# Moving the transposes of the modulation rows ahead of a stage's second weight unit

### Which function is being tuned?

```python
def first_block(x, ...):
    for i in range(2):
        x = x + 0.5 * swiglu(rmsnorm(x, ffn_norm[i, 0]), ffn_w_in[i, 0], ffn_w_out[i, 0])
        h = rmsnorm(x, mix_norm[i])
        if i == 0:
            x = x + chunked_sgu(h, ...)      # spatial gating, h @ a_w_in first
        else:
            x = x + pool_mixer(h, ...)       # pooling, h @ b_w_in first
        x = x + 0.5 * swiglu(rmsnorm(x, ffn_norm[i, 1]), ffn_w_in[i, 1], ffn_w_out[i, 1])
    return rmsnorm(x, final_norm)

def second_block(x, c, ...):
    mod = silu(c) @ w_ada + b_ada            # six groups of 1024: shift, gain, gate, twice
    sh1, sc1, gt1, sh2, sc2, gt2 = split(mod, 6)
    h = rms_norm(x, g_pre_mix) * (1.0 + sc1) + sh1
    ...
```

### What does the change do?

The two transposes of `turn` are issued ahead of the second weight unit's matmuls instead of behind them in the feed-forward and in the spatial gate's input projection. In the pooling's projection they are issued within the second unit, between the second and the third of its four banks. Nothing else changes: the same instructions are issued, and ScalarE's and VectorE's programs keep their order.

```diff
@@ dense_down (the pooling's projection)
                     m = down_unit_by_parts(K, (high_place(K, (u - 1) % HIGHS), ring.part(unit[0])),
                                            lambda kk: (high[:, 2 * u - 2 + kk, :], low[:, 2 * u - 2 + kk, :]),
-                                           False, u == count - 1, banks.full if u == count - 1 else None)
+                                           False, u == count - 1, banks.full if u == count - 1 else None,
+                                           lambda: part.turn(pe) if u == 1 and norm is not None and part is not None else None)
                 m.then_inc(ring.used[unit[0]], 1)
                 if u == 0 and norm is not None:
                     norm.sum_squares(pe, squares)
-                if u == 1 and norm is not None and part is not None:
-                    part.turn(pe)
@@ 
-def down_unit_by_parts(K, weights, moving, first, last, full=None):
+def down_unit_by_parts(K, weights, moving, first, last, full=None, between=lambda: None):
 
     for b in range(4):
+        if b == 2:
+            between()
         for kk in range(2):
@@ dense_up (the spatial gate's input projection)
                 m.then_inc(banks.full[at[0]], 1)
-                if j == 1 and part is not None:
+                if j == 0 and part is not None:
                     part.turn(pe)
@@ feed_forward
             first_unit(K, pe, ring.slot(gate[0]), K.ps[gate_bank[0]], norm, squares).then_inc(banks.full[gate_bank[0]], 1)
-            up_parts(0, up, up_bank, 3, 2)
             if part is not None:
                 part.turn(pe)
+            up_parts(0, up, up_bank, 3, 2)
```

### What did one profiled run look like?

One profiled execution on the slowest core, in us unless ns is written; L12 is line 12 of the kernel. 1 busy time (PEld: TensorE's weight loads), 2 busy tenths in 40 slices (PEclk: granted clock), 3 DMA queues, 4 the chain that ended last, 5 costly groups with the idle time before them and its releaser, 6 DMA issues. The chain is left out here.

```text
span 2903.6 us, 44456 instructions
## 1 busy us (share of the span) xinstructions
PE 2665.9 (92%) x18118; PEld 2048.9 (71%) x18119; DVE 1382.8 (48%) x1899; ACT 909.0 (31%) x1050; POOL 7.6 (0%) x12
## 2 busy tenths in 40 slices
PE   6999799999989989769999999999999789887998
PEld 6999789989979978644444444444444488776988
DVE  4645556566457647534244222221212448254883
ACT  3325335344325422401111211121212352123662
POOL 0000000000000000000000000000000000000000
PEclk8999899999999999859999999999999899898999
DMA  6674535656464640169979999999989533332452
GB/s 210 213 241 141 210 127 185 239 166 235 156 231 153 224 162 15 44 245 409 420 315 419 419 419 419 420 420 420 420 344 400 199 100 118 136 139 87 136 197 73
DMA packets 259037, 698.92 MB, mean 241 GB/s; under 512 B 18529, under 2 KB 177836, under 8 KB 209612
## 3 DMA queue, kind: packets, MB, share of 16 engines
q1 hardware_dynamic: 258594, 697.17, 63.4%
q10 hardware_dynamic: 330, 0.10, 0.0%
HBM read 696.18 MB, written 1.05 MB: 240 GB/s over the span
## 5 line engine op out<-in xcount | busy, mean ns | idle before, releaser
L831 PE MATMUL bank<-h_high,weight_parts 128*128 128x256 f32 x4352 | 781.4, 282 | 16.2 <-DVE weight_parts L819 16.0
L831 PEld LDWEIGHTS bank<-h_high,weight_parts 128*128 128x128 f32 x4352 | 673.3, 189 | 19.9 <-issue 16.3
L819 DVE TENSOR_TENSOR weight_parts<-weight_slots,weight_parts 128x2048 fp32r<-128x2048 f32 x208 | 473.3, 2288 | 251.9 <-ACT weight_parts L813 251.3
L2775 PE MATMUL bank<-weight_slots,item_x 128*64 128x512 f32 x2176 | 499.1, 607 | 22.0 <-DMA weight_slots<-in_w_mlp 22.0
L813 ACT ACTIVATE weight_parts<-weight_slots 128x2048 fp32r<-128x2048 f32 x208 | 394.4, 1911 | 385.1 <-DMA weight_slots<-in_ffn_w_in 113.0
L831 PE MATMUL bank<-h_part,weight_parts 128*128 128x256 f32 x1680 | 474.4, 282 | 0.0
L2775 PEld LDWEIGHTS bank<-weight_slots,item_x 128*64 128x64 f32 x2176 | 152.4, 139 | 315.9 <-issue 290.1
L2950 DVE TENSOR_TENSOR expert_sum_then_keys<-bank,expert_sum_then_keys 128x512 f32<-128x512 f32 x136 | 84.5, 684 | 495.1 <-PE bank L2819 495.1
L831 PEld LDWEIGHTS bank<-h_part,weight_parts 128*128 128x128 f32 x1680 | 317.1, 189 | 0.1
L831 PE MATMUL bank<-hidden_high,weight_parts 128*128 (+1 forms) x1760 | 307.8, 279 | 5.2 <-DVE weight_parts L819 5.2
L831 PEld LDWEIGHTS bank<-hidden_high,weight_parts 128*128 128x128 f32 x1760 | 269.8, 190 | 5.5 <-issue 5.5
(11 more groups left out here) (561 smaller groups left out, 2777.6 us busy)
## 6 DMA issues: line engine op xcount, KB each, us to landing
weight_slots<-in_w_mlp SPq DMA_DIRECT2D x384, 1024.0 KB, 17.3
weight_slots<-in_ffn_w_in SPq DMA_DIRECT2D x88, 1024.0 KB, 5.1
weight_slots<-in_ffn_w_out SPq DMA_DIRECT2D x44, 1024.0 KB, 7.1
weight_slots<-in_ffn_w_up SPq DMA_DIRECT2D x22, 1024.0 KB, 5.2
weight_slots<-in_a_w_in SPq DMA_DIRECT2D x16, 1024.0 KB, 6.7
weight_slots<-in_w_in SPq DMA_DIRECT2D x16, 1024.0 KB, 5.7
weight_slots<-in_ffn_w_down SPq DMA_DIRECT2D x11, 1024.0 KB, 7.3
weight_slots<-in_a_w_out SPq DMA_DIRECT2D x8, 1024.0 KB, 13.7
```

The lines of the kernel that those rows point to most:

```text
L819: K.nc.vector.tensor_tensor(low, place, high.bitcast(F32), ALU.subtract)\
L831: m = K.nc.tensor.matmul(out, stationary[a], moving[b], start=start and n == 0, stop=stop and n == 2, **flags)
L2775: m = nc.tensor.matmul(ps[c // 2][half(c % 2), :], x[:, s, :], ring.slot(s)[:, c * 512:(c + 1) * 512], start=s == 0, stop=s == 7, skip_gro ...
```

### How long did it take before?

| what | value |
|---|---|
| time, median of 3 (lowest to highest) | 2909.01 us (2908.83 to 2910.92) |
| profiled execution, its own time | 2905.45 us |
| span of the profiled execution | 2903.6 us |
| PE busy in the span | 2665.9 us (92%) |
| DVE busy | 1382.8 us (48%) |
| ACT busy | 909.0 us (31%) |
| mean granted clock of TensorE | 0.954 of full |
| stretch 0 to 1080 us (the first block): PE busy | 1003.56 us |
| the same stretch: granted clock, DMA share | 0.97, 0.56 |

### Did it help?

Change in run time: -0.66%.

The kernel with the change takes 2887.64 us (2886.86 to 2888.12), against 2909.12 us before: a ratio of 0.9934 with a 95% interval of 0.9923 to 0.9946, 21.5 us less by the medians.

What follows compares the result with a forecast made beforehand. TensorE was taken to bound the first block; 2909 us less 14 us of stalls and 3 us of low clock gives 2892 us, stated as 2892.5 us, range 2886 to 2899, with 0.94 for faster by over 0.2%.

Steps and rivals of the forecast that it cites:

- Ready before the second unit ends: Second feed-forward: columns written at about 407 us, third unit's low part ready near 409.6, before TensorE ends the second unit at about 411.4.
- just cover the stall: Pooling: the turn in the middle of the second unit comes about 2.8 us earlier, which just covers that stage's stall.
- The transposes only change places: Second feed-forward: the stall goes whole, while the transposes, 0.38 us, are only moved on TensorE.
- The falls of the clock come from the stalls: Granted clock falls behind two stalls, 0.70 over 5.6 us and 0.81 over 9 us, would go too: some 3 us.
- Later stages keep the gain: Stages after the first block wait for the chain and should keep the gain; no separate size given.
- The strongest rival: Weight stream or splitting paces the loop, TensorE waits there instead, second units start 0.4 us later: 2911 us; within 0.2%: 0.05.
- 14 us of stalls: First block: TensorE's stops ahead of the third weight unit in five stages, 14.2 us together, go; 14 us taken away.
- 3 us of clock: Behind two of the stalls: low granted clock loses about 1.7 us each at most; some 3 us go with the stalls.

### Why was the prediction right, and where its size was short?

**The main cause.** The stall was VectorE's: in program order its wait for the transposes stood ahead of its split of the third weight unit, and TensorE transposed only behind the whole second unit. In the trace before, VectorE sat idle for 4.65 us in a feed-forward, and TensorE then waited 2.92 us for the split. Over five stages TensorE waited 14.2 us; after the change it does not wait for a split part anywhere in the first block. That the order and not the transposes' place on TensorE is what cost was shown in the gate and the pooling: with the transposes left behind the second unit and VectorE's split put ahead of its wait the kernel took 6.7 us less, and with the transposes moved there 6.5 us less. In the feed-forwards it is read from the trace; there only the transposes were moved, which alone took 11.3 us away. The Trainium skill, in "PSUM — Partial Sum Buffer", section "Engine vs sequencer instructions", says that the queues of ScalarE and VectorE are strictly first in, first out. The trace agrees: the split was not begun during the idle 4.65 us, though ScalarE had written the high part that it needs at 406.25 us, 5.7 us before the split began.

**Ready before the second unit ends: right.** The prediction had the columns written when VectorE comes free, and the third unit's low part ready 1.8 us before TensorE needs it. In the trace after, the split ends about 1.6 us before the second unit does. In the pooling the transposes were to come 2.8 us earlier, which was to just cover the stall: they came 2.81 us earlier in the stage, and the 2.65 us for which TensorE waited there are gone.

**The transposes only change places: nearly.** In the second feed-forward the second unit starts 8.92 us after the stage's start where it started after 8.70 us, so they cost 0.22 us at the new place. A feed-forward as a whole becomes 3.2 us shorter (194.9 to 191.7 us, neither with a fall of the clock), not 2.92: the trace counts the idle time from the end of the transposes, and they no longer stand between two units.

**The falls of the clock come from the stalls: right.** Behind two stalls of the trace before, the granted clock stood between 1.00 and 0.50 of full, which is between the levels of 2.4 and 1.2 GHz. In the feed-forwards of all traces that have the stall it fell behind 8 of 12; with the stall kept but TensorE's idle time filled by 22 matmuls whose sums nobody reads, behind none of three; without the stalls, behind none of nine. The Trainium skill, in "TensorE: Matmul & The Clock Gate", section "What's actually happening", has an idle array fall back to 1.2 GHz and activity bring 2.4 GHz back, and says that the count of slow matmuls varies between runs of one kernel. The traces agree on both: 0.50 stands in the middle of a fall, and behind stalls of the same 2.92 us a fall cost 1.4 us in most feed-forwards (196.3 against 194.9 us), 2.7 us in one and, in 4 of 12, did not come. The prediction's price was at most 1.7 us each. It counted two falls, as one trace had shown two; a second trace of the kernel before has four, with one behind the gate's stall and one behind the pooling's. In the time alone the 2.0 us that the filled kernel took less are not clear of no change.

**Later stages keep the gain: right.** From the norm behind the first block to the end it took 1842.7 us before and 1840.4 us after; a second profile of each gave 1842.1 and 1842.6 us.

**The strongest rival, that the loop gives the gain back: not seen.** In the feed-forwards TensorE runs without a gap behind the third unit. The gate's input projection is 3.0 us shorter without its stall of 2.75 us (94.85 or 94.86 us in all four traces without it, 97.85 or 97.86 in three of four with it and 99.38 in the fourth, where the clock fell). The gate's stage as a whole is only 1.6 us shorter on the mean (173.8 against 175.5 us), chiefly because its closing projection, behind the loop, ran at a slower pace in three of the four traces without the stall and in none of the four with it. The fourth trace without the stall has the faster pace, so the change does not force the slower one. Whether it makes it likelier is open: over the feed-forwards and the gate the slower pace stood in 7 of 13 stages without the stall and in 4 of 19 with it.

**The size: short by 5 us.** The sum was 14 us of stalls and 3 us of clock, 16.5 us in the number given; 21.5 us were measured, and 20.0 us when both kernels were timed again. Both terms were too small. Without their stalls the three feed-forwards are 3.2 us shorter each, the gate's projection 3.0 and the pooling 2.6, 15.2 us in all for 14.2 us of waits. The falls of the clock, averaged over the traces that have the stalls, make about 4.3 us of an execution and not 3: 3.3 in the feed-forwards, 0.4 in the gate and 0.6 in the pooling. This estimate, with the 2.3 us of a slower pace taken out, gives 19.5 us; the change in the feed-forwards alone gave 11.3 us and that in the gate and the pooling alone 6.5 us, where it gives 12.9 and 6.6. With the paces as the traces happened to have them, the mean stage lengths give 16.3 us. The 0.5 to 2 us between 19.5 us and the medians, or 4 to 5 us if the slower pace belongs to the change, have no shown cause; the intervals, 16 to 22 and 15 to 24 us, hold 16.3 us as well as 19.5.

### What carries over to other kernels?

Where an engine's program has a wait for a small side product ahead of work that the bound engine needs next, either the side product moves earlier or the work moves ahead of the wait; in the two stages where both were tried they gave the same time, and the second changes nothing on the bound engine. Count a short stall of TensorE at more than its idle time: here 3.2 us of stage time for 2.92 us in the waits, and a further 1.4 us or more in 8 feed-forwards of 12 for the clock that falls behind it. One trace shows only the falls that its execution had: two in the first trace of the kernel before, four in the second.

### What was not expected of the hardware?

At a granted clock of 1.00 the same down projection runs at one of two paces. In the fourth feed-forward, the same 45 us of it, counted from 140 us after the stage's start: the windows of the kernel before,

```profile
1005.98:1050.98 45.00, 45.00 (x399) 45.00 (x398) 16.32 (x8) 11.53 (x6) 0.00 (x0) 1.00 0.27 94
```

and of the kernel after,

```profile
991.63:1036.63 45.00, 45.00 (x385) 45.00 (x384) 13.75 (x6) 10.87 (x6) 0.00 (x0) 1.00 0.27 94
```

399 matmuls against 385, 112.8 ns each against 116.9, at the same clock and the same 94 GB/s of loads. It makes 2.3 us of a feed-forward, and two executions of one kernel can differ in it in the same stage: the slower pace stood in 3 of 12 feed-forwards with the stall as it was, in 1 of 3 with it filled and in 4 of 9 without, and in the gate's closing projection in 3 of 8. It may be a part of what executions of one kernel differ by (2898 to 2913 us for the kernel before on one chip); that is not shown, as few of them were traced. What sets the pace was not tried.
